# Moving the layer-1 adaLN projection into layer-0 attention, and streaming the DeltaNet chunk solves

## The edit

The adaLN tables `bad` and `csT` move to permanent SBUF. Setup projects layer 0 alone. In layer 0's attention, after each head pair, three pieces of 256 columns of layer 1's projection are computed (24 in all), through one buffer `wa1`. Attention in both layers has four tiles in flight instead of five. In DeltaNet the groups in lockstep give way to a stream: a solve starts when one of 4 sets of scratch and one of 8 sets of outputs is free, and the state steps take one tile at a time, whose output set is free again when all of its steps are recorded.

```diff
@@ -355,6 +355,8 @@
         nA, nAr = self.sb(P, "nA", [128, 16])
         wonb, wonbr = self.sb(P, "wonb", [128, 256])
         snk, snkr = self.sb(P, "snk", [128, 32])
+        bad, badr = self.sb(P, "bad", [128, 48, 2])
+        csT, csTr = self.sb(P, "csT", [128, 8, 17], BF16)

         def grp_of(t0):
             return min(t0 // 512, 4)
@@ -400,7 +402,7 @@
                 return nc
             self.rows_T(ph, ln_all.ap(), dr["ln_all"], 8, D, lnp, lnpr, "r_ln")
             self.rows_T(ph, w_conv.ap(), dr["w_conv"], 8, 3072, wcv, wcvr, "r_wc")
-            bad, badr = self.sb(ph, "bad", [128, 48, 2])
+
             self.rows_T(ph, b_ada.ap(), dr["b_ada"], 2, 6144, bad, badr, "r_ba")
             if self.stop == "s3":
                 S.flush()
@@ -412,11 +414,11 @@
             pb, pr = self.bank()
             for k in range(8):
                 self.tr(pb[:, k * 17:(k + 1) * 17], crow[:, k * 128:(k + 1) * 128], 17, [crowr], [pr])
-            csT, csTr = self.sb(ph, "csT", [128, 8, 17], BF16)
+
             self.cp("dve", csT[:], pb[:, 0:136].rearrange("p (a b) -> p a b", a=8), [pr], [csTr])
             wa = [self.sb(ph, "wa%d" % i, [128, 8, 512], BF16) for i in range(2)]
             n = 0
-            for l in range(2):
+            for l in range(1):
                 for g in range(12):
                     wt, wr_ = wa[n % 2]
                     n += 1
@@ -468,6 +470,21 @@
         S.flush()
         self.st.close()
         return nc
+
+    def ada_piece(self, l, g, wt, wr_):
+        dr, modT, modr = self.dr, self.modT, self.modr
+        self.dma(wt[:], self.w_ada.ap()[l].rearrange("(k p) n -> p k n", p=128)[:, :, g * 256:(g + 1) * 256],
+                 [dr["w_ada"]], [wr_], q="pool")
+        pb, pr = self.bank()
+        for mmi in range(2):
+            for k in range(8):
+                self.mm(pb[:, mmi * 17:(mmi + 1) * 17], wt[:, k, mmi * 128:(mmi + 1) * 128], self.csT[:, k, :],
+                        k == 0, k == 7, [wr_, self.csTr], [pr])
+        self.tt("dve", modT[:, l, g * 2:(g + 1) * 2, :], pb[:, 0:34].rearrange("p (a b) -> p a b", a=2),
+                AP(self.bad, (g * 2) * 2 + l, [[96, 128], [2, 2], [0, 17]]), ALU.add, [pr, self.badr], [modr])
+        if g == 23:
+            for c0 in (8, 32):
+                self.ts("dve", modT[:, l, c0:c0 + 8, :], modT[:, l, c0:c0 + 8, :], 1.0, None, ALU.add, None, [modr], [modr])

     def mlp_pieces(self, l):
         w_in_l = self.w_in.ap()[l].rearrange("(k p) n -> p k n", p=128)
@@ -675,24 +692,39 @@
                 self.tt("dve", hs[:, 6, :], col(eg), hs[:, 0, :], ALU.mult, [egr, hsr], [hsr])
                 self.ms("pool", kTm[:], 0.0, [kTmr])
                 Lc = locals()
-                groups = [list(range(g0_, min(g0_ + NS, NT))) for g0_ in range(0, NT, NS)]
-
-                def lockstep(gens):
-                    gens = list(gens)
-                    while gens:
-                        for g_ in list(gens):
-                            try:
-                                next(g_)
-                            except StopIteration:
-                                gens.remove(g_)
-                prev = None
-                for gi, grp in enumerate(groups):
-                    gens = [self.gdn_solve(l, h, t, slots[i], outs[gi % 2][i], Lc) for i, t in enumerate(grp)]
-                    if prev is not None:
-                        gens.append(self.gdn_state(l, h, prev[0], outs[prev[1] % 2], Lc))
-                    lockstep(gens)
-                    prev = (grp, gi)
-                lockstep([self.gdn_state(l, h, prev[0], outs[prev[1] % 2], Lc)])
+                order = list(range(17))
+                oslots = [outs[p_][i_] for p_ in range(2) for i_ in range(NS)]
+                free_o = list(range(len(oslots)))
+                free_s = list(range(NS))
+                pend = list(order)
+                active = []
+                solved = {}
+                squeue = list(order)
+                stgen = None
+                st_o = None
+                while pend or active or squeue or stgen is not None:
+                    while pend and free_s and free_o:
+                        t_ = pend.pop(0)
+                        ss_ = free_s.pop(0)
+                        oo_ = free_o.pop(0)
+                        active.append((self.gdn_solve(l, h, t_, slots[ss_], oslots[oo_], Lc), t_, ss_, oo_))
+                    for it_ in list(active):
+                        try:
+                            next(it_[0])
+                        except StopIteration:
+                            active.remove(it_)
+                            free_s.append(it_[2])
+                            solved[it_[1]] = it_[3]
+                    if stgen is None and squeue and squeue[0] in solved:
+                        t_ = squeue.pop(0)
+                        st_o = solved.pop(t_)
+                        stgen = self.gdn_state(l, h, [t_], [oslots[st_o]], Lc)
+                    if stgen is not None:
+                        try:
+                            next(stgen)
+                        except StopIteration:
+                            stgen = None
+                            free_o.append(st_o)
                 self.dma(self.p_sd.ap()[l, h], Sst[:], [Sstr], [dr["p_sd"]])
                 self.dma(self.s_sd.ap()[l, :, h].rearrange("b k v -> k b v"), Sb[:], [Sbr], [dr["s_sd"]])
                 self.dma(self.oa.ap()[h], oaT[:], [oaTr], [dr["oa"]])
@@ -1022,7 +1054,9 @@
             qTm, qTmr = sb("qTm2", [128, 16, 128], BF16)
             pTm, pTmr = sb("pTm", [128, 16, 128], BF16)
             bufsets = [(sb("scs%d" % i, [128, 2, 256]), sb("pns%d" % i, [128, 2, 256]), sb("pTs%d" % i, [128, 2, 2, 128], BF16),
-                        sb("sms%d" % i, [128, 16])) for i in range(5)]
+                        sb("sms%d" % i, [128, 16])) for i in range(4)]
+            if l == 0:
+                wa1, wa1r = sb("wa1", [128, 8, 256], BF16)
             negsnk, negsnkr = sb("negsnk", [128, 32])
             self.ts("dve", negsnk[:], self.snk[:], -1.0, None, ALU.mult, None, [self.snkr], [negsnkr])
             if self.debug:
@@ -1122,7 +1156,7 @@
                         self.cp("act", obT[pa, tc], pb3[pa, a * 128:(a + 1) * 128], [pr3], [obTr])
                     yield

-                NW = 5
+                NW = 4
                 pending = list(range(NT))
                 active = []
                 freeb = list(range(NW))
@@ -1136,6 +1170,9 @@
                         except StopIteration:
                             active.remove(g_)
                             freeb.append(g_[1])
+                if l == 0:
+                    for g_ in range(hp * 3, hp * 3 + 3):
+                        self.ada_piece(1, g_, wa1, wa1r)
                 self.dma(self.ob.ap()[hp], obT[:], [obTr], [dr["ob"]])
             S.flush()

```

## What the kernel has to compute

```python
DEPTH = 2; D_MODEL = 1024; H_A = 8; CHUNK = 64; H_B = 16; WINDOW = 128
def trunk_layer(x, c, p, ...):
    mod = (silu(c) @ p['w_ada'] + p['b_ada'])[:, None, :]         # adaLN: 1024 -> 6144, per sequence
    sh1, sc1, gt1, sh2, sc2, gt2 = split(mod, 6)
    h = x * (1 + sc1) + sh1
    proj = h @ p['w_in']
    # branch A, per head: gated delta rule in chunks
    #   a = I + strict_lower(kb k^T * decay);  u = a^-1 (v*beta);  w = a^-1 (kb*exp(g))      (solve)
    #   v_new = u - w S;  o = qg S + qk v_new;  S = S*gl + kd^T v_new                         (state)
    #   o_a = rmsnorm(o) * silu(z)
    # branch B: sliding-window attention with sinks and a relative-position bias
    #   s = q k^T * 0.125 + bias;  p = exp(s - mx);  o_b = (p / denom) v
    mixed = sigmoid(g_a) * (o_a @ p['w_pa']) + sigmoid(g_b) * (o_b @ p['w_pb'])
    x = layer_norm(ALPHA * x + gt1 * (mixed @ p['w_out']))
    h2 = x * (1 + sc2) + sh2
    x = layer_norm(ALPHA * x + gt2 * (relu(h2 @ p['w_up'])**2 @ p['w_down']))
```

## Where the time went without the edit

| | |
|---|---|
| time, median of 2 runs | 9853.03 us (9819.66 to 9886.4) |
| profiled execution | 9870.5 us, span 9869.0 us |
| spans of the eight cores | 9752.0 to 9869.0 us |
| PE busy | 6416.1 us, 65% |
| DVE / ACT / POOL busy | 3493.3 (35%) / 3389.9 (34%) / 1775.2 us (18%) |
| ACT table loads | 282, 361.8 us |
| adaLN weight loads in setup | 24 of 1024 KB |
| adaLN matmuls in setup | 151.9 to 303.7 us |
| first weight load of layer-0 attention | 2803.2 us |
| first load of its result in the MLP | 3779.4 us |

### Its profile

How to read it: one execution, slowest core, us unless ns; L and a number is a source line. 1 busy time by engine, 2 the same in 40 slices (tenths; PEclk the granted TensorE clock), 3 DMA queues, 4 the chain that set the end, 5 groups by cost and what they waited for, 6 DMA issues and landing times. The chain is left out here.

```text
span 9869.0 us, 155003 instructions; the slowest of 8 cores (9752.0 to 9869.0 us)
## 1 busy us (share of the span) xinstructions
PE 6416.1 (65%) x41244; PEld 4671.9 (47%) x41244; DVE 3493.3 (35%) x10305; ACT 3389.9 (34%) x10022; POOL 1775.2 (18%) x3649
## 2 busy tenths in 40 slices
PE   1377677877752446778648777778785244688776
PEld 0276566776632233333337766667773233333334
DVE  0254444455513442211134544444550344211112
ACT  0144334444423443222224433344442344312231
POOL 0032222332210001011113322223320000011110
PEclk9988878888876667889878888878886666778887
DMA  6601222201020002332342022211003000232323
GB/s 100 133 5 31 34 34 34 34 6 22 17 38 26 17 17 101 115 126 104 130 116 31 5 34 34 34 34 26 4 15 43 22 17 17 91 117 103 115 99 143
DMA packets 405768, 549.43 MB, mean 56 GB/s; under 512 B 173147, under 2 KB 339867, under 8 KB 371388
## 3 DMA queue, kind: packets, MB, share of 16 engines
q1 hardware_dynamic: 203430, 432.49, 12.9%
q0 software_dynamic: 201504, 107.03, 8.7%
HBM read 576.55 MB, written 132.33 MB: 72 GB/s over the span
## 5 line engine op out<-in xcount | busy, mean ns | idle before, releaser
L224 PE MATMUL pb<-cm,pns 128*128 128x128 f32 x1056 | 230.6, 407 | 731.7 <-DVE pns L234 731.7
L228 ACT ACT_TABLE_LOAD x282 | 361.8, 1283 | 926.1 <-PE pb L220 412.2
L220 PE MATMUL pb<-h,wt 128*128 128x512 bf16 (+1 forms) x2560 | 524.2, 366 | 199.3 <-ACT h L228 152.3
L220 PE MATMUL pb<-upT,wt 128*128 128x512 bf16 (+1 forms) x2560 | 535.2, 375 | 92.7 <-POOL upT L234 57.3
L224 PEld LDWEIGHTS pb<-cm,pns 128*128 128x128 f32 x1056 | 206.1, 219 | 747.8 <-issue 747.8
L234 DVE TENSOR_TENSOR m_P<-pb,m_P 128x128 f32<-128x128 f32 x1296 | 376.3, 290 | 425.9 <-PE pb L220 407.6
L234 POOL TENSOR_TENSOR upT<-ur 128x512 bf16<-128x512 f32 (+1 forms) x320 | 291.5, 911 | 1222.9 <-PE pb L220 832.5
L220 PEld LDWEIGHTS pb<-h,wt 128*128 128x128 bf16 x2560 | 238.8, 103 | 487.5 <-issue 307.3
L220 PE MATMUL pb<-hT,wg 128*128 128x512 bf16 (+1 forms) x1920 | 429.6, 388 | 42.5 <-ACT u L249 42.5
L230 ACT ACTIVATE pns<-scs,sms 128x256 f32<-128x256 f32 (+1 forms) x544 | 269.3, 495 | 489.0 <-DVE sms L244 463.9
L244 DVE SCALAR_TENSOR_TENSOR xt<-r,xt 128x512 f32<-128x512 f32 (+1 forms) x80 | 49.0, 612 | 1085.4 <-ACT xt L228 1083.7
(11 more groups left out here) (279 smaller groups left out, 15951.9 us busy)
## 6 DMA issues: line engine op xcount, KB each, us to landing
wt<-wsc SPq DMA_DIRECT2D x260, 1024.0 KB
wa<-w_ada POOLq DMA_DIRECT2D x24, 1024.0 KB, 11.4
wg<-w_in POOLq DMA_DIRECT2D x64, 256.0 KB, 5.1
s_sd<-Sb SPq DMA_DIRECT2D x16, 1024.0 KB
wsc<-w_up POOLq DMA_DIRECT2D x16, 1024.0 KB, 20.4
wsc<-w_down POOLq DMA_DIRECT2D x16, 1024.0 KB, 17.4
xt<-xs SPq DMA_DIRECT2D x8, 2048.0 KB
xin<-x_tok SPq DMA_DIRECT2D x17, 512.0 KB
```

Source lines behind the costliest of these rows:

```text
L220: self.S.op("pe", lambda e: e.matmul(out, lhsT=lhsT, rhs=rhs, start=start, stop=stop), rd=rd, wr=wr)
L224: self.S.op("pe", lambda e: e.transpose(out=out, in_=in_, identity=idn), rd=list(rd) + [self.identr], wr=wr)
L228: self.S.op("act", lambda e: e.activation(out=out, in_=in_, func=func, bias=bias, scale=scale), rd=rd, wr=wr)
```

## Forecast, written ahead of the run

No single engine was taken to bound the kernel: setup waits for adaLN weights, attention batches go step after step, TensorE is nearly full in the solves. 9853 - 83 + 190 + 30 - 40 = 9950 us, range 9840 to 10060.

## On the chip

Slower: a run takes 2.5% more time than it did.

The changed kernel is slower: ratio 1.0248 to the kernel before, 95% interval 1.016 to 1.0336. It is slower beyond the noise; whether by more than 2% the interval leaves open. All its runs have a median of 10271.21 us (10050.03 to 10339.2), those of the kernel before 9927.05 us (9790.43 to 10089.01); in many runs one half of the chip was disturbed, and the ratio leaves those out. The profiled execution after took 10069.2 us, before 9870.5 us.

A forecast was written before the change was run, and what follows sets the result against it.

The forecast's parts named there:

- setup: Setup before layer 0: twelve fewer adaLN loads, consumed 6.9 us each, take away about 83 us.
- the adaLN pieces: Layer-0 attention: three half-size loads per head pair, about 9.3 us a piece, nothing hidden, 24 us per pair, 190 us in all.
- the tiles in flight: Attention, both layers: four tiles instead of five; batch time nearly proportional to tiles, extra batch about 2 us per pair, 30 us.
- streaming: DeltaNet solves: streaming fills TensorE gaps, keeping 2.5 us per head after losses, 40 us saved over 16 heads.
- the tail of state steps: End of a head's solves: about five tiles remain after the last solve, at some 5 us each.
- the filled gaps: Solves: streaming can fill at most the 4 us TensorE gaps, 10 to 12 us a head.
- The strongest way to the other side: Solves and adaLN: streaming keeps 12 us per head, 192 us; half the adaLN loads hide behind the attention tail; about 9700 us.

## Afterwards

### Why the prediction was wrong

The forecast was 9950 us, 97 us over the 9853.03 us of before, in a range to 10060; the measured ratio 1.0248 makes it about 10097 us (9853.03 x 1.0248), 244 us over. The direction was right. Of the four terms of the sum one was right (setup), one was 40 us too high (the adaLN pieces), one was a third of what was measured (the tiles in flight, 30 instead of 96 us), and one was wrong in sign (streaming, -40 instead of +61 to +76 us); the last is the largest error. The term that was too high hid part of the other two.

The main cause of the outcome is the move of layer 1's adaLN projection, together with the fifth tile in flight, given up for its buffer. In setup a whole load of it cost 6.9 us; between head pairs nothing runs beside its loads, and 24 half-size ones through one buffer add 150 us to layer 0's attention (192.0 us growth, less 42.2 us that seven pairs grow in layer 1, where there are no such loads), against 76 us saved in setup. With the same pieces put inside the loop over tiles, seven pairs fell from 821.2 to 693.5 us, against 692.7 with four tiles and no pieces at all, and the mean span fell by 143 us. Four tiles in flight (a set of buffers takes 5,184 bytes a partition, the new weight buffer 4,096) cost about 96 us more (6.0 us for each of 16 pairs), and streaming the solves 61 to 76 us. The parts add up to about the whole: -76 + 150 + 96 + 76 = 246 us. Timed one by one, the adaLN move alone gave a ratio of 1.0096, four tiles alone 1.0101 and streaming alone 1.0041, together 1.024. The fifth tile need not have gone: with the pieces loaded into the buffer of the phase's first weights, five tiles fit, and the move alone cost 70 us.

1. *Setup, -83 us for twelve loads fewer at 6.9 us.* Right within 10%: the last matmul starts 76 us earlier (220.6 instead of 297.0 us, mean of the cores), and the first head's solves start 74 us earlier (449.4 instead of 523.2 us).
2. *Three pieces of 9.3 us a pair, wholly exposed, +190 us.* The mechanism was right, the size was not. A half-size load lands in 5.6 us, not 7, and a piece takes 7.1 us, not 9.3; that makes 18 to 19 us a pair and 150 us in all. The estimate lay between a smaller and a larger load (4.3 and 11.4 us), but the larger was read with two in flight at once, and its landing time was no measure of one load alone.
3. *Four tiles in flight, +2 us a pair, 30 us in all.* This step failed. It took the 21 us of a batch as proportional to its tiles, so that five batches instead of four would cost little more. With four tiles as the only change, a pair took 99.0 us instead of 92.4 and 92.9, and the kernel 1.0% more (0.5 to 1.6%): one batch more costs 6.0 us, for the same tiles. The batches say the same, more roughly: from 21.8 us with five tiles to 18.2 with four, the fifth had cost 3.5 us, where a fifth of the batch would be 4.4. What is paid once a batch reads as the path of a single tile through ten dependent steps on three engines (TensorE, VectorE, ScalarE).
4. *Streaming, -40 us.* This step failed in sign. With streaming as the only change, the stretch of a head's solves took 210.0 us instead of 200.1. The prediction named the table loads and the tail of state steps, but set them at less than what the filled gaps give. In lockstep four tiles do their Silu together, then their Exp together, and share the switches. The stream starts in groups too (four, four, three in the head looked at); its last six tiles start one by one, and each of them switches to Silu and to Exp for itself alone. ACT's timeline, core 0, one round of Silu (o_zw), Exp (m_Ds) and Sqrt (sm), 3.8 us of it table loads: first before, for four tiles, then after, for one.

```profile
1519.55 0.37 ACT L228 ACTIVATE m_t<-pb,hs 128x128 f32<-128x128 f32 x1 [2.24 <-PE pb L220]
1519.98 1.28 ACT L228 ACT_TABLE_LOAD   x1
1521.27 0.79 ACT L228 ACTIVATE o_zw<-pb 128x128 f32<-128x128 f32 x4
1522.32 1.28 ACT L228 ACT_TABLE_LOAD   x1 [0.26 <-PE pb L220]
1523.61 0.79 ACT L228 ACTIVATE m_Ds<-pb 128x128 f32<-128x128 f32 x4
...
1524.76 1.28 ACT L228 ACT_TABLE_LOAD   x1
1526.05 0.20 ACT L228 ACTIVATE sm<-sm 128x1 f32<-128x1 f32 x1
```

```profile
1504.99 1.28 ACT L228 ACT_TABLE_LOAD   x1 [0.62 <-DVE m_T L234]
1506.29 0.28 ACT L228 ACTIVATE o_zw<-pb 128x128 f32<-128x128 f32 x1
...
1506.91 1.28 ACT L228 ACT_TABLE_LOAD   x1
1508.20 0.28 ACT L228 ACTIVATE m_Ds<-pb 128x128 f32<-128x128 f32 x1
...
1508.84 1.28 ACT L228 ACT_TABLE_LOAD   x1
1510.14 0.20 ACT L228 ACTIVATE sm<-sm 128x1 f32<-128x1 f32 x1
```

   The Silu and the Sqrt bring a head's solves 13 table loads in lockstep and 24 streamed ((282 - 74) / 16 and (458 - 74) / 16, where 74 loads are left in either kernel without them). Each of the 11 more cost 0.9 us of the solves (9.9 / 11). With the Silu and the Sqrt replaced by Identity in both orders, and these switches gone, the streamed solves took 197.35 us and the lockstep ones 197.1: the table loads are the whole loss, and what else the order changes, the filled gaps and the tail of single state steps, comes out even. Neither of those two was measured by itself. The Trainium skill, on the page "ScalarE: Activation LUTs", in the section "Table sets: the hidden batching unit", gives the rule that fits: batch activation calls by set, not by function. The same page of the Trainium skill, in the section "What ACT_TABLE_LOAD costs", states 1283 ns for a load and a further drain of about 1380 ns. The first figure is that of the rows; the second does not show in them: the activation starts 0.01 us after the load ends (1519.98 + 1.28, 1521.27), and less than 0.1 us lies between the activation ahead and the load (1519.55 + 0.37, 1519.98).
5. *What the prediction did not see.* Because the last tile, tile 16, is solved early, GpSimd issues the next head's weights 23.7 us before the state store instead of 7.7 us, and the next head's solves begin 5 to 7 us sooner after it. That gives back a good half of what the solves lose (9.9 us for each of 16 heads, 158 us), so that streaming costs 61 to 76 us: from the first head's solves to layer 1's last state store, without the first MLP, 61 us with streaming as the only change, 76 us in the changed kernel.

The strongest way to the other side had two conditions: that the solves keep 12 us a head, and that half of the adaLN loads hide. Neither held. For the second the loads would have to be issued while tiles are in flight, and the changed kernel issues them behind the last tile of a pair; issued among the tiles, all of them hid, not half.

What stays open: the streaming's total, timed alone, is 0.4% (-0.2 to +1.0%), and its 61 to 76 us come from the stretches of the profiled executions, not from the timing. In layer 0 the stretch between two heads has a standard deviation of 9 us before the change, so that sum is rough. That the fixed part of a batch is the path of one tile is read from the order of the steps; no run shortened that path. A second buffer for the adaLN loads, with the pieces left behind the loop, was not tried.

### What to carry to other kernels

Work moved to "where the engine idles" has to be issued inside that idle time, with its load ahead of it; put behind a loop, with one buffer, it pays a whole load for each piece, here 7 us for 0.6 us of matmuls. When several items go through a chain of steps in turn, split a batch's time into its fixed and its per-item part, by comparing two batch sizes of the trace, before taking one out of flight. And before breaking a lockstep, count what it shares: here it was the table switches of ACT.

### What the runs showed of the hardware

In the changed kernel a GpSimd-issued load of 512 KB (as bf16, read as float32), with no other weight load ahead of it, lands in 5.6 us (median of 24), while of the 1024 KB loads of setup, two in flight, the median takes 11.7 us; in the kernel before one of those is used up every 6.9 us. No run here shows a single one of that size alone. A table load's price depends on where it stands: 13 loads a head cost the lockstep solves 3.0 us (0.23 us each; 2.0 us, if only cores 4 to 7 of the kernel before are taken), and 24 cost the streamed solves 12.6 us (0.53 us each), though each keeps ACT busy for 1.283 us in both.
